# A two-layer hybrid decoder trunk: input-projection weights loaded ahead of their stages, and the NSA projection in two software-pipelined halves

### Which function is being tuned?

```python
def reference(x, ...):                       # x (8, 2048, 1024) float32, two layers
    for l in range(DEPTH):
        xn = _rms(x, norm1_g[l])
        (gu, gv, q, kc, vc, ks_, vs_, kw, vw, ng, ca, cb, sB, sC, sh) = jnp.split(
            jnp.einsum('bsd,de->bse', xn, w_in[l]), split_points, axis=-1)
        y_a = _gmlp_spatial_gate(jax.nn.gelu(gu), jax.nn.gelu(gv), ...)
        y_b = _nsa(q, kc, vc, ks_, vs_, kw, vw, ng, ...)
        z = ca * jax.nn.sigmoid(cb)
        z = _causal_depthwise_conv(z, conf_conv_w[l]) + conf_conv_b[l]      # 31 taps
        y_c = jax.nn.silu(_layernorm(z, conf_ln_g[l], conf_ln_b[l]))
        y_d = sB * _causal_depthwise_conv(sC * sh, sconv_w[l])              # 3 taps
        ys = jnp.stack([y_a, y_b, y_c, y_d], axis=2)
        proj = jnp.einsum('bsnc,ncd->bsnd', ys, w_branch[l])
        gates = jax.nn.sigmoid(jnp.einsum('bsd,de->bse', xn, w_gate[l]) + b_gate[l]).reshape(B, S, N_MIXERS, D)
        x = x + jnp.einsum('bsd,de->bse', jnp.sum(gates * proj, axis=2), w_out[l])
        hn = _rms(x, norm2_g[l])
        hid = jnp.square(jax.nn.relu(jnp.einsum('bsd,df->bsf', hn, w_mlp1[l])))
        x = x + jnp.einsum('bsf,fd->bsd', hid, w_mlp2[l])
    return x
```

### What was edited?

The loads of `win`, the input-projection weights, move to an earlier stage. At the head of a layer, ahead of the norm, two are issued: the compression weights into `wbuf0` and the second NSA block into `wbuf1`. The first NSA block goes into `wbuf0` in the second half of the compression stage. The gMLP and Conformer weights are issued at the end of the NSA projection, ahead of the barrier of attention. The first part of the short convolution's weights is issued in the gMLP stage behind its matmuls, the second at the end of the Conformer stage. For this the Conformer weights move to the place of `wbuf1`. The loop of the NSA projection is cut in two: `stageA` (matmuls, root mean square, normalisation, copies of values) of tile t + 1 is emitted ahead of `stageB` (transposes and scaled copies) of tile t, with two buffers `qn`. In attention, a fourth PSUM bank (bank 6) takes score tiles and three of them, not two, are emitted ahead.

```diff
@@ -348,7 +348,6 @@
             kss = sm[:, 48:50]
             ksd = sm[:, 50:52]
             krs = sm[:, 52:54]
-            wload(wbuf0[:, :, 0:256], win_d[l, :, :, W_BF:W_BF + 256], [("wbuf", 0)])
             wload(w2sb, cw2_d[l, :, :].rearrange("p (k c) -> p k c", k=2), [("w2sb",)])
             for kv in range(2):
                 wload_flat(o_w1, 4096, cw1_d[l, kv, :, :, :].rearrange("p l e -> p (l e)"), [("w1sb",)])
@@ -357,6 +356,8 @@
                     mmg(ps(bk), [(wbuf0[:, k, kv * 128:(kv + 1) * 128], XN[:, k, c * 512:(c + 1) * 512]) for k in range(8)],
                         [("wbuf", 0)] + xnk(c), [PK(bk)])
                     cpy(kcsb[:, c * 512:(c + 1) * 512], ps(bk), [PK(bk)], [("kcsb", c)], eng="act")
+                if kv == 1:
+                    wload(wbuf0, win_d[l, :, :, W_BT1:W_BT1 + 512], [("wbuf", 0)])
                 kcv = kcsb.rearrange("p (m b) -> p m b", b=16)
                 pe_ = pp[:, l * NPP + C_PE + kv * 32: l * NPP + C_PE + kv * 32 + 32]
                 for a in range(2):
@@ -409,8 +410,6 @@
             gs = R(o_gs, 192, F32)
             sq = R(o_sq, 512, F32)
             qn = R(o_qn, 512, BF16)
-            wload(wbuf0, win_d[l, :, :, W_BT1:W_BT1 + 512], [("wbuf", 0)])
-            wload(wbuf1[:, :, 0:268], win_d[l, :, :, W_BT2:W_BT2 + 268], [("wbuf", 1)])
             for h in range(2):
                 dma("sp", Y[:, 6 + h, :], eall_d[h, :, :], (), [("Y", 6 + h, t) for t in range(NT)])
                 mset(KWt(h), 0.0, [("KW", h, t) for t in range(NT)])
@@ -426,8 +425,12 @@
             gq = pp[:, l * NPP + C_GQ: l * NPP + C_GQ + 1]
             gks = pp[:, l * NPP + C_GK + 1: l * NPP + C_GK + 2]
             gkw = pp[:, l * NPP + C_GK + 2: l * NPP + C_GK + 3]
-            for t in range(NT):
-                ba, bb, bt = rot("b1a", [0, 1]), rot("b1b", [2, 3]), rot("b1t", [4, 5])
+            qnb = [R(o_qn, 512, BF16), R(o_qn + 1024, 512, BF16)]
+
+            def stageA(t):
+                ba, bb = [0, 1][t % 2], [2, 3][t % 2]
+                qn = qnb[t % 2]
+                qi = t % 2
                 tc_ = slice(t * 128, (t + 1) * 128)
                 mmg(ps(ba), [(XN[:, k, tc_], wbuf0[:, k, :]) for k in range(8)], [("XN", t), ("wbuf", 0)], [PK(ba)])
                 mmg(ps(bb)[:, 0:268], [(XN[:, k, tc_], wbuf1[:, k, 0:268]) for k in range(8)], [("XN", t), ("wbuf", 1)], [PK(bb)])
@@ -437,37 +440,42 @@
                      [("sq", 0), ("sq", 1)], [("ssq",)])
                 act(sd8, ssq, AF.Sqrt, [("ssq",)], [("sd8",)], bias=1e-6, scale=1.0 / 64)
                 recip(r8, sd8, [("sd8",)], [("r8",)])
                 tt(qn[:, 0:256].rearrange("p (j i d) -> p i j d", j=2, i=2), ps(ba)[:, 0:256].rearrange("p (i j d) -> p i j d", i=2, j=2),
                    r8[:, 0:4].rearrange("p (i j) -> p i j", i=2).unsqueeze(3).broadcast_to([128, 2, 2, 64]), ALU.mult,
-                   [PK(ba), ("r8",)], [("qn", 0)])
+                   [PK(ba), ("r8",)], [("qn", qi, 0)])
                 tt(qn[:, 256:384].rearrange("p (h d) -> p h d", h=2), ps(ba)[:, 256:384].rearrange("p (h d) -> p h d", h=2),
-                   r8[:, 4:6].unsqueeze(2).broadcast_to([128, 2, 64]), ALU.mult, [PK(ba), ("r8",)], [("qn", 2)])
+                   r8[:, 4:6].unsqueeze(2).broadcast_to([128, 2, 64]), ALU.mult, [PK(ba), ("r8",)], [("qn", qi, 2)])
                 tt(qn[:, 384:512].rearrange("p (h d) -> p h d", h=2), ps(bb)[:, 0:128].rearrange("p (h d) -> p h d", h=2),
-                   r8[:, 6:8].unsqueeze(2).broadcast_to([128, 2, 64]), ALU.mult, [PK(bb), ("r8",)], [("qn", 1)])
+                   r8[:, 6:8].unsqueeze(2).broadcast_to([128, 2, 64]), ALU.mult, [PK(bb), ("r8",)], [("qn", qi, 1)])
                 cpy(vs_[:, t, :, 0:64], ps(ba)[:, 384:512].rearrange("p (h d) -> p h d", h=2), [PK(ba)], [("vs", t)], eng="act")
                 cpy(vw_[:, t, :, 0:64], ps(bb)[:, 128:256].rearrange("p (h d) -> p h d", h=2), [PK(bb)], [("vw", t)], eng="act")
                 cpy(gs[:, t * 12:(t + 1) * 12], ps(bb)[:, 256:268], [PK(bb)], [("gs",)], eng="act")
-                qv = qn.rearrange("p (h d) -> p h d", h=8)
+
+            def stageB(t):
+                bt = [4, 5][t % 2]
+                qn = qnb[t % 2]
+                qi = t % 2
+                tc_ = slice(t * 128, (t + 1) * 128)
                 pT = psb(bt).rearrange("p (a s) -> p a s", a=8)
                 tps([(pT[:, 0, :], qn[:, 0:128]), (pT[:, 1, :], qn[:, 128:256]),
                      (pT[:, 2, :], qn[:, 256:384]), (pT[:, 3, :], qn[:, 384:512])], ident,
-                    [("qn", 0), ("qn", 1), ("qn", 2), ("cb",)], [PK(bt)])
+                    [("qn", qi, 0), ("qn", qi, 1), ("qn", qi, 2), ("cb",)], [PK(bt)])
                 act(Y[0:64, QSLOT[0], tc_], pT[0:64, 0, :], AF.Copy, [PK(bt), ("pp",)], [("Y", QSLOT[0], t)], scale=gq[0:64, :])
                 act(Y[64:128, QSLOT[2], tc_], pT[64:128, 0, :], AF.Copy, [PK(bt), ("pp",)], [("Y", QSLOT[2], t)], scale=gq[64:128, :])
                 act(Y[0:64, QSLOT[1], tc_], pT[0:64, 1, :], AF.Copy, [PK(bt), ("pp",)], [("Y", QSLOT[1], t)], scale=gq[0:64, :])
                 act(Y[64:128, QSLOT[3], tc_], pT[64:128, 1, :], AF.Copy, [PK(bt), ("pp",)], [("Y", QSLOT[3], t)], scale=gq[64:128, :])
                 ts(Y[0:64, 6, tc_], pT[0:64, 2, :], gks[0:64, :], None, ALU.mult, None, [PK(bt), ("pp",)], [("Y", 6, t)])
                 ts(Y[64:128, 7, tc_], pT[64:128, 2, :], gks[64:128, :], None, ALU.mult, None, [PK(bt), ("pp",)], [("Y", 7, t)])
                 ts(KWt(0)[0:64, tc_], pT[0:64, 3, :], gkw[0:64, :], None, ALU.mult, None, [PK(bt), ("pp",)], [("KW", 0, t)])
                 ts(KWt(1)[64:128, tc_], pT[64:128, 3, :], gkw[64:128, :], None, ALU.mult, None, [PK(bt), ("pp",)], [("KW", 1, t)])
+
+            stageA(0)
+            for t in range(NT):
+                if t + 1 < NT:
+                    stageA(t + 1)
+                stageB(t)
+            wload(wbuf0, win_d[l, :, :, W_A:W_A + 512], [("wbuf", 0)])
+            wload(wbuf1, win_d[l, :, :, W_C:W_C + 512], [("wbuf", 1)])
             act(gs, gs, AF.Sigmoid, [("gs",)], [("gs",)])
 
         def nsa_attn(l):
@@ -530,7 +538,7 @@
                         for ix, kt in enumerate(kts):
                             n_ = len(items)
                             items.append(dict(br=br, hq=hq, h=hq // 2, bo=bo, kt=kt, first=(ix == 0), lastg=(ix == len(kts) - 1),
-                                              bs=[0, 1, 7][n_ % 3], Ei=n_ % 4))
+                                              bs=[0, 1, 7, 6][n_ % 4], Ei=n_ % 4))
 
                 def geom(it):
                     kt, br = it["kt"], it["br"]
@@ -582,7 +590,7 @@
                         tt(yb[:, :, hq * 64:(hq + 1) * 64], yb[:, :, hq * 64:(hq + 1) * 64], tmp, ALU.add,
                            [("tmpa",)] + [("yb", q) for q in range(4)], [("yb", q) for q in range(4)])
 
-                LOOK = 2
+                LOOK = 3
                 for i in range(min(LOOK, len(items))):
                     emit_S(items[i])
                 for i in range(len(items)):
@@ -612,7 +620,6 @@
             mv = sm[:, 168:200].rearrange("p (t a) -> p t a", t=NT)
             sd16 = sm[:, 200:216]
             rs16 = sm[:, 216:232]
-            wload(wbuf0, win_d[l, :, :, W_A:W_A + 512], [("wbuf", 0)])
             dma("sp", wsf, ws_d[l, :, :], (), [("wsf",)])
             tt(wsm.rearrange("p (g s) -> p g s", g=4), wsf.rearrange("p (g s) -> p g s", g=4),
                M_ge.unsqueeze(1).broadcast_to([128, 4, 128]), ALU.mult, [("wsf",), ("cb",)], [("wsm",)])
@@ -627,6 +634,7 @@
                 act(v[:, t, :], ps(ba)[:, 256:512], AF.Gelu_apprx_tanh, [PK(ba)], [("v", t)])
                 T.op("dve", lambda e, t=t: e.bn_stats(st6, v[:, t, :]), [("v", t)], [("st6",)])
                 T.op("dve", lambda e, t=t: e.bn_aggr(mv[:, t, :], st6), [("st6",)], [("mv", t)])
+            wload(wbuf0, win_d[l, :, :, W_D:W_D + 512], [("wbuf", 0)])
             act(sd16, mv[:, :, 1], AF.Sqrt, [("mv", t) for t in range(NT)], [("sd16",)], bias=1e-5, scale=1.0)
             recip(rs16, sd16, [("sd16",)], [("rs16",)])
             lng = pp[:, l * NPP + C_LNG: l * NPP + C_LNG + 256]
@@ -649,7 +657,7 @@
 
         def conf(l):
             T.barrier()
-            wbuf0 = R(0, 4096, BF16).rearrange("p (k c) -> p k c", k=8)
+            wbuf0 = R(8192, 4096, BF16).rearrange("p (k c) -> p k c", k=8)
             ZW = 30 + S
             zpad = R(16384, 2 * ZW, BF16).rearrange("p (c s) -> p c s", c=2)
             o2 = 16384 + 8320
@@ -663,7 +671,6 @@
             rstd = R(o3 + 14336, 512, F32)
             zc = R(o3 + 16384, 512, F32)
             base = l * NPP
-            wload(wbuf0, win_d[l, :, :, W_C:W_C + 512], [("wbuf", 0)])
             mset(zpad[:, :, 0:30], 0.0, [("zpad", -1)])
             for cc in range(2):
                 cw = pp[:, base + C_CW + cc * 31: base + C_CW + (cc + 1) * 31]
@@ -673,9 +680,9 @@
                 ch = slice(c * 512, (c + 1) * 512)
                 for cc in range(2):
```

(30 more changed lines are left out.)

### What does the profiler show before the change?

How to read it: one execution, slowest core, us unless ns; L and a number is a source line. 1 busy time by engine, 2 the same in 40 slices (tenths; PEclk the granted TensorE clock), 3 DMA queues, 4 the chain that set the end, 5 groups by cost and what they waited for, 6 DMA issues and landing times.

```text
span 3644.7 us, 41146 instructions; the slowest of 8 cores (3621.7 to 3644.7 us)
## 1 busy us (share of the span) xinstructions
PE 2593.0 (71%) x13074; PEld 1208.6 (33%) x13074; DVE 1342.4 (37%) x2791; ACT 1069.7 (29%) x2043; POOL 42.3 (1%) x74
## 2 busy tenths in 40 slices
PE   2353467365788888999954535654667888799999
PEld 1221233122333334444432213321223333344444
DVE  2434443512322224334354354434132222343343
ACT  4133454121233324111332335531212333322111
POOL 0000000000000000000000000000000000000000
PEclk9575667687999998999966757667889999899999
DMA  4200000001211012221112000000012110221122
GB/s 128 41 1 1 1 1 15 12 0 18 44 29 29 15 24 47 47 47 24 24 18 41 1 1 1 1 15 12 0 18 44 30 29 15 49 45 34 37 47 93
DMA packets 28993, 98.26 MB, mean 27 GB/s; under 512 B 2288, under 2 KB 16624, under 8 KB 23920
## 3 DMA queue, kind: packets, MB, share of 16 engines
q0 software_dynamic: 22624, 74.57, 11.5%
q1 hardware_dynamic: 6160, 21.06, 1.7%
HBM read 161.79 MB, written 8.39 MB: 47 GB/s over the span
## 4 chain that ended last, share of the span: by engine, by line
PE 65%; DVE 15%; ACT 7%; issue 6%; DMA 5%; DVEq 1%; SPq 0%; ACTq 0%; POOLq 0%
PE ps L233 58%; DVE R L265 8%; PE ps L238 6%; ACT R L256 5%; DMA R<-win 3%; PE ps L244 2%; ACT L256 1%; DVE R L268 1%; ACT Y L256 1%; DVE XN L265 1%; DVE small L268 1%; DVEq L814 1%; DMA R<-wo 1%; DVE R L277 1%; DVE small L277 1%
## 5 line engine op out<-in xcount | busy, mean ns | idle before, releaser
L233 PE MATMUL ps<-XN,R 128*128 128x512 bf16 x4864 | 1116.2, 384 | 123.6 <-DMA R<-win 78.5
L256 ACT ACTIVATE R<-ps 128x512 f32<-128x512 f32 (+9 forms) x1188 | 552.5, 504 | 1260.4 <-PE ps L233 1069.6
L233 PEld LDWEIGHTS ps<-XN,R 128*128 128x128 bf16 x4864 | 479.9, 99 | 715.1 <-issue 156.9
L265 DVE TENSOR_TENSOR R<-ps,R 128x512 bf16<-128x512 f32 (+1 forms) x296 | 204.7, 692 | 848.9 <-ACT R L256 755.2
L233 PE MATMUL ps<-R,Y 128*128 128x512 bf16 x2048 | 443.3, 379 | 0.0
L233 PE MATMUL ps<-R 128*128 128x512 bf16 (+1 forms) x1264 | 265.4, 380 | 193.4 <-DVE R L265 168.8
L265 DVE TENSOR_TENSOR X<-X,ps 128x512 f32<-128x512 f32 x320 | 220.1, 688 | 360.2 <-PE ps L233 360.2
L256 ACT ACTIVATE R<-ps,ppt 128x512 f32<-128x512 f32 x272 | 186.9, 687 | 490.3 <-PE ps L233 490.3
L244 PE MATMUL ps<-cbt,R 128*128 128x128 bf16 x778 | 104.6, 293 | 288.7 <-DVE R L265 114.7
L233 PEld LDWEIGHTS ps<-R,Y 128*128 128x128 bf16 x2048 | 200.4, 98 | 241.6
L265 DVE TENSOR_TENSOR Y<-R 128x512 bf16<-128x512 f32 x256 | 177.2, 692 | 271.1 <-ACT R L256 271.1
(11 more groups left out here) (69 smaller groups left out, 1330.9 us busy)
## 6 DMA issues: line engine op xcount, KB each, us to landing
R<-w POOLq DMA_DIRECT2D x16, 2048.0 KB, 14.1
R<-wg POOLq DMA_DIRECT2D x16, 1024.0 KB, 8.8
X<-x SPq DMA_DIRECT2D x16, 512.0 KB, 11.6
R<-win POOLq DMA_DIRECT2D x8, 1024.0 KB, 9.8
out<-X SPq DMA_DIRECT2D x16, 512.0 KB, 2.6
R<-cw POOLq DMA_DIRECT2D x4, 1024.0 KB, 9.4
R<-wb POOLq DMA_DIRECT2D x16, 256.0 KB, 9.5
R<-wo POOLq DMA_DIRECT2D x2, 2048.0 KB, 14.4
```

The lines of the kernel that those rows point to most:

```text
L233: ins = e.matmul(out, l, r, start=(i == 0), stop=(i == n - 1))
L256: T.op("act", lambda e: e.activation(out, in_, func, **kw), reads, writes)
L265: T.op(eng, lambda e: e.tensor_tensor(out, in0, in1, op), reads, writes)
```

### How fast was the old version?

| | |
|---|---|
| Time, median of 2 runs | 3641.8 us (3640.22 to 3643.39) |
| Profiled execution, its own time | 3646.24 us |
| Its span (slowest core) | 3644.7 us; the eight cores 3621.7 to 3644.7 us |
| Mean granted TensorE clock | 0.84 of full on each core |
| TensorE matmul / weight load busy | 2593.0 us (71%) / 1208.6 us (33%) |
| VectorE / ScalarE busy | 1342.4 us (37%) / 1069.7 us (29%) |
| Chain that ended last, by engine | PE 65%, DVE 15%, ACT 7%, issue 6%, DMA 5% |
| Chain, loads of input-projection weights (`R<-win`) | 3% |

### What did the forecast say?

It took engines standing still around barriers or waiting in one chain, in each layer's first half, as the bound. Loads 74, projection loop 32 and attention 20 us sum to 126 us, 3516 us; forecast 3517 us, range 3480 to 3560.

### Did it help?

The edit saved 3.8% of the run time.

The changed kernel takes 3512.0 us (median) against 3648.0 us for the kernel before; the ratio is 0.962, 95% interval 0.959 to 0.965. It is 3.8% faster. The profiled execution has a span of 3510.4 us against 3644.7 us.

A forecast was written before the change was run, and what follows sets the result against it.

The forecast's parts named there:

- 74 for the loads: Early weight loads, both layers: 2 x (9 + 5 + 8 + 12 - 3) + 12 = 74 us won.
- 32 for the loop: NSA projection: next tile's matmuls overlap the chain, about 1 us on 16 tiles in two layers, 32 us won.
- 20 for attention: Attention: a third score tile in flight wins about 10 us a layer, 20 us, as masked tiles wait for exponential and mask.
- 5 us for gMLP: gMLP stage: 5 us of its 9.35 us wait won, since it still fetches and transposes its spatial weights.
- 8 for the Conformer stage: Conformer stage: moving its projection weight load ahead wins 8 us a layer.
- 12 for the short convolution: Short convolution: moving its weight load ahead wins all 12 us of the wait (11.98 us in the first layer).
- 9 at the head of the projection: NSA projection: 9 us of its 12.84 us wait won, since it still clears its buffers first (10.76 us of VectorE).
- 9 at the head of layer 1: Compression load issued ahead of layer 1: 9 us won.
- the 3 us a layer charged for the barrier of attention: Barrier of attention: it now waits for two loads issued just ahead of it, minus 3 us a layer.
- a tile of 6.6 us instead of 7.37 us: NSA projection: ScalarE and VectorE stay in one loop, together 6.6 us a tile, where a tile takes 7.37 us.
- The head of layer 0: Compression load in layer 0: it competes with the loading of x, so only 3 us won.
- strongest way to a slower end: Projection: next tile's chain ahead of copies on ScalarE, tile 10 us, 84 lost against 74 won, 3652 us; slower 0.02.

### Why was the prediction right?

**The main cause.** The kernel is 3.8% faster because three kinds of standing still were taken out of its narrow stages, while the busy time of the engines changed little (TensorE 2593 to 2550 us, VectorE 1342 to 1336 us). With the early loads alone the kernel took 3591 us against 3643 us, 52 us less. With everything but the pipelined projection loop it took 3560 us against 3510 us, so the loop is worth 50 us. With everything but the longer look-ahead in attention it took 3541 us, so that is worth 31 us. Together these are 133 us, and the two profiled spans differ by 134 us (3644.7 and 3510.4 us). The prediction was 3517 us, by a sum of 126 us: 74 for the loads, 32 for the loop and 20 for attention. The mechanisms were right. That the sum came within 8 us is in part luck: by the stages of the changed kernel, as means over the eight cores and summed over both layers, the loads won some 67 us of the 74 forecast, the loop 38 of 32 and attention 31 of 20. Taken by themselves the loads gave only 52 us and the loop 50, since the loop also hides part of what the loads cost.

**Early loads: right stage by stage, but not 74 us by themselves.** The prediction took from each removed wait what still stands behind it: 5 us for gMLP, 8 for the Conformer stage, 12 for the short convolution, 9 at the head of the projection, 9 at the head of layer 1. As means over the eight cores, for layer 0 and layer 1, the changed kernel won 5.8 and 5.2 us, 9.0 and 9.1 us, 9.9 and 9.1 us in the first three and 6.8 us at the head of layer 1; with the early loads alone the projection stage won 8.0 and 5.7 us. What is left is what was named: on the profiled core gMLP waits 3.02 us for its spatial weights, the Conformer stage 8.46 us for its diagonal matrices on VectorE, the projection for its clears (its first reduction starts at 167.43 us, as the last long clear ends). The short convolution was put too high because 12 us was the wait on one core in one layer. The largest step that did not hold for the loads alone is the 3 us a layer charged for the barrier of attention. Some 16.5 us pass from the issue of the two loads behind the projection's last matmul to the first matmul of attention, and the barrier between waits for them. In series 7 us of other work follow the issue, and attention waits 9 to 10 us in layer 0 on the profiled cores (8.9 and 7.1 us as means for the two layers, with the loads alone). Pipelined, 14 us follow, and it waits 2.8 us (2.5 and 1.1 us as means). So the 3 us hold only together with the pipelined loop; alone, the loads pay 8.5 and 6.7 us there.

**The projection loop: right, and worth more than its own tiles.** The forecast was a tile of 6.6 us instead of 7.37 us, from the loop of scaled copies, scalings, reduction, root, reciprocal, products and copies. It called the difference of 0.77 us about 1 us and so came to 16 us a layer. That rounding was luck: the tile it read was shorter than the average. Over layer 0 a tile took 7.68 us on average before and takes 6.41 us after. On the profiled core 17.9 us a layer go when the loop alone is put back in series. What the pipelining removed is ScalarE's wait for TensorE: in the tile that the forecast read, ScalarE stood 1.24 and 0.42 us for matmuls ahead of its two squares, and after the change it stands for none there. The transposes are ready 6.4 us before ScalarE gets to copy them (252.71 and 259.09 us), so the matmuls no longer count. The other 7 us a layer are the wait that the loop hides for the early loads. The Trainium skill, page "PSUM — Partial Sum Buffer", section "Engine vs sequencer instructions", says that the queues of ScalarE and VectorE are strictly first in, first out and that matmuls start and complete in program order. The trace agrees: the reduction of the next tile starts at 249.35 us, right behind the last scaling of the tile before, which ends at 249.32 us.

**Attention: the mechanism right, the size 15.6 us a layer instead of 10.** The forecast said that masked tiles wait for the exponential and the mask and that a third score tile in flight would win about 10 us a layer; it gave no working for the 10. With two score tiles ahead and all else changed the stage took 298.2 us as before, with three ahead 282.7 us. A fourth PSUM bank without the third tile ahead left it at 298.1 us, and three ahead with the old three banks gave 283.0 us. So what counts is that the score matmul of a later tile stands ahead of a value matmul that still waits for its mask. Yet the first chunk of queries, where every tile needs a mask, won nothing (59.4 to 59.1 us). There VectorE has four small operations at the end of each head, and in the trace after the next head's masks start right as they end (311.31 and 311.38 us), once every 3.57 us; before the change it was 3.46 us. So VectorE sets the pace there, and a score tile more does not help. The other chunks won 5.0, 4.9 and 5.3 us. In the plain stretches between masks ScalarE runs without a break both before and after (10 exponentials in 4.74 us before, 12 in 5.38 us after). The gain is made once for each head, at its masked tiles. In the last chunk, from one head's reciprocal to the next, a head over the selected blocks (16 tiles, 4 of them masked) goes from 7.9 to 8.1 us to 7.5 to 7.6 us, and a head over the window (8 tiles, all masked) from 5.9 us to between 4.8 and 5.2 us. The timeline shows it at the diagonal tiles of a head of the last chunk. Before, ScalarE stands still twice, each time for a score matmul that stands behind value matmuls:

```profile
548.47 0.28 ACT L256 ACTIVATE R<-ps 128x128 bf16<-128x128 f32 x1 [0.25 <-PE ps L238]
548.54 0.38 PE L238 MATMUL ps<-Y 128*128 128x512 bf16 x1
...
549.01 7.14 ACT L256 ACTIVATE R<-ps 128x512 bf16<-128x512 f32 x15 [0.27 <-PE ps L238]
```

and after, at the same place of a head, once:

```profile
521.07 2.55 ACT L256 ACTIVATE R<-ps 128x512 bf16<-128x512 f32 x5 [0.24 <-PE ps L238]
```

**The head of layer 0: about 1 us instead of 3.** The forecast let the early loads cost the loading of x some of what they win; they cost nearly all of it (0.1 us won between the two slowest cores, 1.0 us as the mean over eight). In the first 60 us of the changed kernel's trace the queue of the two loads moved 1.07 MB and took 16.2% of the time of 16 engines, 9.7 us of them all:

```profile
q1 hardware_dynamic: 2992, 10.05, 52.6%
q0 software_dynamic: 2080, 1.07, 16.2%
```

The last sum of squares over x then starts at 47.21 us, and at 37.83 us with the two loads held back until x has landed. The Trainium skill, page "DMA: Bandwidth & Descriptors", section "Issuing engines are not separate DMA queues", says that transfers from the scalar, sync or gpsimd engine run on the same 16 DMA engines and interleave. The trace agrees with its 9.4 us.

**Where the strongest way to a slower end failed.** The prediction's way to a slower kernel let the next tile's chain stand ahead of the last tile's copies on ScalarE and stretch the tile to 10 us. The order is as feared, but the next tile's matmuls are done by then, so ScalarE goes through without waiting for TensorE, and the tile shrinks to 6.41 us on average.

### What carries over to other kernels?

Look behind every load that a change takes off the path: the time won is the distance to the next thing that ends last (here, on the profiled cores, 6.0 of 9.9 us for gMLP, 9.0 of 18.2 us for the Conformer stage, and all of 12.7 us for the short convolution), and a load moved ahead of a barrier that waits for all transfers still has to fit into the work between its issue and that barrier. Changes that look separate can pay for each other: here the pipelined loop gave the early loads 7 us more cover a layer. A load moved into a stretch in which the DMA engines are full takes its time from the transfers already there: here 1.07 MB delayed the end of x by 9.4 us. And read a wait on more than one core and in each repetition before it goes into a sum: 12.7 us on the slowest core was 10.0 us on average in that layer and 9.2 us in the next.

### What did the runs show of the hardware?

Two loads of 1.07 MB in all (bfloat16, cast from float32), in 2080 small packets, took 16.2% of the time of the 16 DMA engines over 60 us. The queue that brought x and the constants moved 10.05 MB in 52.6%, so by these two shares the two loads took the engines for as long as an estimated 3 MB of that queue would have. Held back until x had landed, they took 14.3%, and each landed in under 6 us instead of 12 and 23 us. Two loads of 1 MB each at the end of the projection held attention for 15.6 us from the issue of the second in layer 0 and for 14.5 us in layer 1, where a single one had held gMLP for 9.35 us.
